# A hybrid four-mixer block on one core: fillers and single products moved in TensorE's written-out order, with the copies and waits that go with them

## The chip, the core and the metric

The kernel runs on one NeuronCore of a Trainium2 chip. The core has TensorE (matmuls, PE in the profile, with its weight loads as PEld), VectorE (DVE), ScalarE (ACT), GpSimd (POOL) and SyncE (SP), which here only issues transfers. The metric is the device time of one execution in microseconds (us).

## The reference, cut to what matters

One layer on 512 tokens and 16 learned meta tokens: a normalisation, one wide projection, four token mixers side by side, a gated sum of their projections, and a squared-ReLU MLP.

```
h = rms(x) * valid
z = h @ w_in                                    # split among the mixers and gates
y_sb  = stick_breaking_attention(aq, ak, av)    # cumulative sums of log(1 - sigmoid)
y_ret = silu(bg) * retention(bq, bk, bv)
r, decay, k, v, kk, a, g = rwkv7_project(c_in, ...)
y_rw  = rwkv7_mix(...)                          # state scan, group norm, bonus, times g
y_sw  = sliding_window_attention(dq, dk, dv)
x = x + (sum_i sigmoid(gate_i) * (y_i @ P_i)) @ w_o
x = x + squared_relu_mlp(rms(x), w_up, w_down)
```

The end of `rwkv7_mix`, per head of 64 channels, is what the change touches most:

```
mean, var of y over the head;  y = (y - mean) * rsqrt(var + eps) * ln_g + ln_b
y = (y + sum(r * k * r_k) * v) * g
```

## The kernel before, in words

Every engine has its own program, written out in one order, and semaphores tie them together. Dense products run at TensorE as three products of rounded halves (`h_hi*w_hi`, `h_lo*w_hi`, `h_hi*w_lo`; lines 1843 to 1845): ScalarE rounds a loaded weight tile to `w_hi` (line 932), GpSimd makes the rest `w_lo` (line 814) once `w_hi` is there. A dense job (24 such products) is cut into pieces, and `pieces(k)` in the mixers' code puts the next k pieces of the list there, as fillers, while other engines work on what TensorE needs next. The list of jobs has one order; a filler that is moved takes whichever piece is next at its new place. When a job's last piece is done, ScalarE copies its result out of PSUM (lines 1048, 1083, 1085) and then rounds the weight tile that takes the freed slot, inside its own `pieces`, at the same place of its own order.

The mixers come one after the other. **RWKV** goes through the meta tokens (block 0) and four blocks of 128 tokens, each two chunks of 64. A block's end is: `wz` products (2375), then for head groups g = 0 and 1 the products of the state (2390 to 2399), on which VectorE makes `rw_md` and `rw_ng` (1783 to 1786), then for each chunk the step of the state (2415), the outputs (2430, 2427 and 2437), and VectorE's new state `rw_q`: line 1797 reads PSUM, line 1799 adds two SBUF tiles. ScalarE copies the outputs (1331). The next block starts with transposes (2320) that wait for the last `rw_q`; ScalarE (1305, 1307) and VectorE (1724, 1726) copy them, and the products of line 2335 wait for these copies. Fillers per place stand in `RW_FILL`: `mn` lies between the two groups, `end` behind the second.

**RWKV's normalisation** runs over four tiles t of 128 channels. Per tile TensorE makes four float32 products: the head sum (2445), the bonus (2451), the gate g (2452) and the head sum of squares (2454). VectorE centres (1804), multiplies the bonus (1811), scales, shifts, adds (1815 to 1817), multiplies by the gate (1819: `yf_ready`), and forms `y_lo` (1824) behind ScalarE's `y_hi` (1355). TensorE waits for `yf_ready` of tile t - 1 before the bonus and gate of tile t, since the gate's bank is then free. Fillers: `RW_NORM_FILL`.

**Stick-breaking** has 8 heads. `sb_keys` copies the meta keys in 8 small copies on VectorE (1543); the next jobs of the list are the value projections, whose results VectorE takes out (1477, 1479). `sb_arg(h)` adds suffix sums to the scores: products with `sb_s_hi`, `sb_s_lo`, `sb_cs_hi`, `sb_cs_lo` (2083, 2087); `sb_cs_hi` is ScalarE's (1146), `sb_cs_lo` VectorE's (1576). ScalarE's exponentials (1151, 1153) wait for `z_arg`, and the next head's scores (2070) for these. **Sliding window** has 8 steps: scores (2226, 2233), VectorE reads them (1656, 1660), softmax, transposes (`sw_turn`, 2249 to 2252), output. `sw_turn(i)` waits for the probabilities of step i and until VectorE has read the scores of step i + 1.

The order of stages behind RWKV is the list in `run_after_rw`, which every engine walks with the functions it has.

Of the kernel before, what the change touches and what calls it, by code (L numbers as in the profile page):

```python
# [6 lines left out]
ALU = mybir.AluOpType  # L7
# [33 lines left out]

RW_FILL = [dict(tok=1, score=0, c1=[3, 1, 1, 1, 1], tu=[0, 1, 1, 2, 2], f=1, wz=1, mn=1, end=2)] + \
          [dict(tok=1, score=0, c1=[3, 1, 1, 1, 1, 1], tu=[0, 2, 2, 2, 2, 2], f=1, wz=1, mn=1, end=3)] * NB
RW_PREP_FILL = [4, 8]
RW_NORM_FILL = [2, 2, 2, 4]
SB_FILL = [(2, 0)] * 7 + [(2, 2)]
# [182 lines left out]
def build(nc, x, meta, weights, lora, consts, params, gain, out):  # L231
    with ExitStack() as ctx:
# [385 lines left out]
        def run_after_rw(pieces, jobs, f):  # L618


            def g(name, *a):
                if name in f:
                    f[name](*a)


            g("reload_early")
            g("sb_prep")
            g("sb_keys")
            g("sb_z", 0)
            jobs(2)  # L630
            g("sb_soft", 0)
            jobs(NB - 2)
            g("sb_meta", 0)
            jobs(NB + 2)
            g("sb_values")
            for h in range(SBH):
                g("sb_mask", h)
                g("sb_sums", h)
                pieces(SB_FILL[h][0])
                g("sb_arg", h)  # L640
                if h + 1 < SBH:
# [36 lines left out]
            g("sw_scores", 0)  # L678
            g("sw_probs", 0)
            for i in range(2 * NB):  # L680
                if i + 1 < 2 * NB:
                    g("sw_scores", i + 1)
                pieces(SW_FILL[i][0])
                g("sw_turn", i)
                if i + 1 < 2 * NB:
                    g("sw_probs", i + 1)
                pieces(SW_FILL[i][1])
                g("sw_out", i)
                g("sw_gate")
# [115 lines left out]
        def _(pool):  # L805
# [90 lines left out]
            for b in range(NB + 1):  # L896
                fill = RW_FILL[b]
                level_mask(b, 0)
                level_mask(b, 1)
                pieces(fill["tok"] + fill["score"])  # L900
                for l in range(levels_of[b]):
                    if 1 <= l < levels_of[b] - 1:
                        level_mask(b, l + 1)
                    pieces(fill["c1"][l] + fill["tu"][l])
                pieces(fill["f"] + fill["wz"] + fill["mn"] + fill["end"])
            pieces(sum(RW_NORM_FILL))
            run_after_rw(pieces, jobs, {
                "sb_prep": sb_prep, "sb_mask": sb_mask, "sb_amask": sb_amask,
# [5 lines left out]
        def _(act):  # L914
# [387 lines left out]
            for b, (n, c0) in enumerate(rw_blocks):  # L1302
# [26 lines left out]
                for ci, (_, col, _) in enumerate(chunks_of(b)):  # L1329
                    act.wait_ge(yy_done, 2 * (b - 1) + ci + 1)  # L1330
                    A(KR[:, :, 0, col:col + CH], four(pst[:, 6 + ci, 0:256]), ACT.Copy).then_inc(yy_copied, 1)

            loaded, in_window = [None], [False]

# [11 lines left out]
            post_square(0)  # L1346
            for t in range(4):
                act.wait_ge(postv_done, t + 1)
                link(A(post["rs"][:], pst[:, 7 - 4 * (t % 2), :], ACT.Ln, scale=1.0 / HD, bias=RW_LN_EPS))
                A(post["rs"][:], post["rs"][:], ACT.Exp, scale=-0.5).then_inc(postr_ready, 1)  # L1350
                if t < 3:
# [13 lines left out]
        def _(dve):  # L1365
# [434 lines left out]
                    dve.wait_ge(q_ready, c + 1)  # L1800

            def post_center(t):
                dve.wait_ge(post_done, 3 * t + 1)
                V.scalar_tensor_tensor(out=KR[:, t, 0, MB:L], in0=pst[:, 4 - 3 * (t % 2), :], scalar=-1.0 / HD,
                                       in1=KR[:, t, 0, MB:L], op0=ALU.mult, op1=ALU.add).then_inc(postc_ready, 1)

            post_center(0)
            for t in range(4):
                y = KR[:, t, 0, MB:L]
                dve.wait_ge(post_done, 3 * t + 2)  # L1810
                V.tensor_tensor(post["bon"][:], pst[:, 5, :], RV[:, t, MB:L], ALU.mult)
                if t < 3:
                    post_center(t + 1)
                dve.wait_ge(postr_ready, t + 1)
                link(V.tensor_tensor(y, y, post["rs"][:], ALU.mult))
                link(V.tensor_scalar(y, y, PAR("rw_ln_g", t), PAR("rw_ln_b", t), ALU.mult, ALU.add))
                link(V.tensor_tensor(y, y, post["bon"][:], ALU.add))
                dve.wait_ge(post_done, 3 * t + 3)
                V.tensor_tensor(y, y, pst[:, 6, :], ALU.mult).then_inc(yf_ready, 1)
                dve.wait_ge(yh_ready, t + 1)  # L1820
                if t == 0:
                    for i in range(2):
                        dve.wait_ge(spill_out[i], 16 * ((len(SPILL_NO) + 1 - i) // 2))
                V.tensor_tensor(y_lo[:, t, :], y, y_hi[:, t, :].bitcast(F32), ALU.subtract).then_inc(yl_ready, 1)

            run_after_rw(pieces, jobs, dict(
                sb_keys=sb_keys, sb_meta=sb_meta, sb_soft=sb_soft, sb_sums=sb_sums, sb_end=sb_end, ret_gate=ret_gate, ret_gate_low=ret_gate_low,
# [6 lines left out]
        def _(pe):  # L1834
# [240 lines left out]
            def sb_arg(h):  # L2075
# [35 lines left out]
                pe.wait_ge(cs_split, 2 * h + 1)  # L2111
                add(0, P, ones, sb_cs_hi[:, 0:SBW[1]])
                add(1, P, ones, sb_cs_hi[:, SBW[1]:])
                pe.wait_ge(s_lo, 2 * h + 2)
                add_own(1, 1)
                pe.wait_ge(cs_split, 2 * h + 2)
                add(0, P, ones, sb_cs_lo[:, 0:SBW[1]]).then_inc(z_arg, 1)
                add(1, P, ones, sb_cs_lo[:, SBW[1]:]).then_inc(z_arg, 1)
                for cs in (sb_cs_hi, sb_cs_lo):
                    last = add_meta(P, cs[:, 0:SBW[1]])  # L2120
# [186 lines left out]
            for b, (n, c0) in enumerate(rw_blocks):  # L2307
# [100 lines left out]
                for ci, (_, col, _) in enumerate(chunks):  # L2408
# [25 lines left out]
                    for t in range(4):  # L2434
                        for par_ in range(2):
                            r = slice(HD * par_, HD * par_ + HD)
                            last = M(pst[r, 6 + ci, CH * t:CH * t + CH], QQ[r, c % 2, t, :], KR[r, t, 1, col:col + CH],
                                     start=False, stop=True, skip_group_check=True)
                    last.then_inc(yy_done, 1)

            pe.wait_ge(yy_copied, 2 * NB)
            pe.wait_ge(par_ready, 5)
# [1 line left out]
            def post_sum(t):  # L2444
                M(pst[:, 4 - 3 * (t % 2), :], headsum, KR[:, t, 0, MB:L], start=True, stop=True).then_inc(post_done, 1)

            post_sum(0)
            for t in range(4):
                if t:
                    pe.wait_ge(yf_ready, t)  # L2450
                M(pst[:, 5, :], headsum, BON[:, t, MB:L], start=True, stop=True).then_inc(post_done, 1)
                M(pst[:, 6, :], g2[:, P * t:P * t + P], SG[:, MB:L], start=True, stop=True).then_inc(post_done, 1)
                pe.wait_ge(postq_ready, t + 1)
                M(pst[:, 7 - 4 * (t % 2), :], headsum, post["sq"][:], start=True, stop=True).then_inc(postv_done, 1)
                if t < 3:
                    post_sum(t + 1)
                pieces(RW_NORM_FILL[t])
            pe.wait_ge(yf_ready, 4)

            run_after_rw(pieces, jobs, dict(  # L2460
# [36 lines left out]
```

## Time and profile before

| | |
|---|---|
| runs of the kernel, us | 1204.44, 1203.28, 1204.14 (median 1204.14) |
| profiled execution, us | 1203.32, of which the span of instructions is 1201.6 |
| TensorE | busy 1175.7 us, 98% of the span |
| VectorE, ScalarE, GpSimd | 42%, 41%, 39% |
| granted TensorE clock | 9 or more tenths of full speed in every fortieth of the span, mean 1.000 |

A row of the trace gives the start in us from the span's first instruction, the length, engine, line, what is written and read, how many instructions the row stands for, and in brackets how long the engine had been idle before it and which instruction ended that. Starts of matmuls are recorded; their ends are modelled.

### The profile page before, as it was taken

The page shows a single profiled execution, that of the slowest core. Times are in us where ns is not written, and L with a number is a line of the kernel's source. Part 1 is how long each engine was busy: PE and PEld are TensorE (multiplying, and loading weights), DVE is VectorE, ACT ScalarE, POOL GpSimd, SP SyncE. Part 2 cuts the span into 40 slices and gives each one's busy share as a digit, 9 for nine tenths or more (in the row PEclk, how much of TensorE's full clock was granted, in tenths as well). Part 3 has the DMA queues.
Part 4 walks back from the last instruction along what each step waited for, and adds up shares of the span by engine and source line. Part 5 has one row for each costly group of instructions (what it writes and reads, how often), then busy time and mean ns, then how long its engine had stood idle before and what let it go on. Part 6 is the DMA issues. An engine that isn't in the chain of part 4 may idle for free.

```text
span 1201.6 us, 20666 instructions
## 1 busy us (share of the span) xinstructions
PE 1175.7 (98%) x8782; PEld 962.4 (80%) x8782; DVE 502.9 (42%) x994; ACT 489.8 (41%) x808; POOL 468.5 (39%) x288
## 2 busy tenths in 40 slices
PE   8999999999999899999999999999999999999998
PEld 7998877887788578667777787778888888888887
DVE  4799435454554553533362585272522000222000
ACT  6455323222323443776635634443643312243210
POOL 3443435325443125323342532353334544344541
PEclk9999999999999999999999999999999999999999
DMA  6222323222222142211522221242232323232330
GB/s 250 89 73 86 116 80 107 65 76 96 89 73 72 35 146 65 65 36 71 197 88 62 86 76 53 73 174 88 70 105 88 123 92 102 70 106 88 123 123 35
DMA packets 35998, 111.47 MB, mean 93 GB/s; under 512 B 4273, under 2 KB 9137, under 8 KB 35394
## 3 DMA queue, kind: packets, MB, share of 16 engines
q1 hardware_dynamic: 30288, 98.59, 24.5%
q10 hardware_dynamic: 5106, 11.43, 2.7%
q8 instruction: 70, 1.15, 0.4%
q0 software_dynamic: 512, 0.13, 0.1%
q14 instruction: 22, 0.18, 0.0%
HBM read 99.43 MB, written 9.04 MB: 90 GB/s over the span
## 4 chain that ended last, share of the span: by engine, by line
PE 82%; DVE 10%; ACT 5%; POOL 2%; issue 2%; DMA 0%; DVEq 0%; ACTq 0%
PE pst L1843 18%; PE pst L1845 17%; PE pst L1844 17%; PE pst L2019 5%; PE pst L2017 5%; PE pst L2018 5%; POOL w_lo L814 1%; PE pst L2358 1%; ACT w_hi L932 1%; PE pst L2350 1%; PE pst L2136 1%; PE pst L2083 1%; PE pst L2320 1%; PE pst L2335 1%; DVE cdif L1411 1%
## 5 line engine op out<-in xcount | busy, mean ns | idle before, releaser
L814 POOL TENSOR_TENSOR w_lo<-raw,w_hi 128x1024 fp32r<-128x1024 f32 x164 | 402.3, 2458 | 634.0 <-ACT w_hi L932 622.3
L1843 PE MATMUL pst<-h_hi,w_hi 128*128 128x512 f32 (+1 forms) x704 | 255.5, 363 | 1.3 <-DVE h_lo L1384 0.7
L1845 PE MATMUL pst<-h_hi,w_lo 128*128 128x512 f32 (+1 forms) x704 | 242.8, 345 | 0.0
L1844 PE MATMUL pst<-h_lo,w_hi 128*128 128x512 f32 (+1 forms) x704 | 242.5, 344 | 0.0
L932 ACT ACTIVATE w_hi<-raw 128x1024 fp32r<-128x1024 f32 x164 | 171.9, 1052 | 140.2 <-PE pst L2019 114.2
L1843 PEld LDWEIGHTS pst<-h_hi,w_hi 128*128 128x128 f32 x704 | 133.1, 189 | 25.4 <-issue 5.7
L1845 PEld LDWEIGHTS pst<-h_hi,w_lo 128*128 128x128 f32 x704 | 132.9, 189 | 15.9
L1844 PEld LDWEIGHTS pst<-h_lo,w_hi 128*128 128x128 f32 x704 | 133.2, 189 | 15.1 <-issue 2.2
L1843 PE MATMUL pst<-x_hi,w_hi 128*128 128x512 f32 (+1 forms) x272 | 102.6, 377 | 0.4 <-DVE x_lo L1715 0.4
L1844 PE MATMUL pst<-x_lo,w_hi 128*128 128x512 f32 (+1 forms) x272 | 102.4, 377 | 0.0
L1845 PE MATMUL pst<-x_hi,w_lo 128*128 128x512 f32 (+1 forms) x272 | 102.4, 376 | 0.0
L2017 PE MATMUL pst<-w_hi,u_hi 128*128 128x512 f32 x256 | 99.6, 389 | 0.0
L2018 PE MATMUL pst<-w_lo,u_hi 128*128 128x512 f32 x256 | 99.6, 389 | 0.0
L2019 PE MATMUL pst<-w_hi,u_lo 128*128 128x512 f32 x256 | 99.6, 389 | 0.0
L1502 DVE TENSOR_TENSOR usq<-ub 128x512 f32<-128x512 f32 x32 | 23.2, 725 | 121.3 <-ACT ub L1102 121.3
L1102 ACT ACTIVATE ub<-pst 128x512 f32<-128x512 f32 x32 | 19.1, 598 | 106.7 <-PE pst L1845 106.7
L1523 DVE TENSOR_TENSOR x<-pst,x 128x512 f32<-128x512 f32 x12 | 7.5, 684 | 124.0 <-PE pst L2019 124.0
L1843 PEld LDWEIGHTS pst<-x_hi,w_hi 128*128 128x128 f32 x272 | 51.2, 188 | 9.9 <-issue 0.6
L1845 PEld LDWEIGHTS pst<-x_hi,w_lo 128*128 128x128 f32 x272 | 51.2, 188 | 9.4
L1844 PEld LDWEIGHTS pst<-x_lo,w_hi 128*128 128x128 f32 x272 | 51.2, 188 | 9.3
L1048 ACT ACTIVATE stage<-pst 128x512 f32<-128x512 f32 (+5 forms) x31 | 17.0, 548 | 96.2 <-PE pst L1845 96.1
L2018 PEld LDWEIGHTS pst<-w_lo,u_hi 128*128 128x128 f32 x256 | 48.0, 188 | 10.0
(339 smaller groups left out, 2022.7 us busy)
## 6 DMA issues: line engine op xcount, KB each, us to landing
raw<-in_weights SPq DMA_DIRECT2D x164, 512.0 KB, 3.3
xt<-in_x SPq DMA_DIRECT2D x4, 512.0 KB, 5.0
wait_gate<-stage ACTq DMA_DIRECT2D x8, 256.0 KB, 2.7
gate_t<-wait_gate ACTq DMA_DIRECT2D x1, 2048.0 KB, 9.4
x<-in_x ACTq DMA_DIRECT2D x1, 2048.0 KB, 7.9
out<-x SPq DMA_DIRECT2D x7, 256.0 KB, 3.6
cst<-in_consts SPq DMA_DIRECT2D x1, 1524.0 KB, 10.7
wait_ret_g<-stage ACTq DMA_DIRECT2D x4, 256.0 KB, 3.0
```

Source lines behind the costliest of these rows:

```text
L814: nc.gpsimd.tensor_tensor(w_lo[:, u % W_SLOTS, :], raw[:, u % RAW_SLOTS, :], w_hi[:, u % W_SLOTS, :].bitcast(F32), ALU.subtract).then_inc( ...
L932: nc.scalar.activation(w_hi[:, u % W_SLOTS, :], raw[:, u % RAW_SLOTS, :], ACT.Copy)\
L1048: A(buf_in, src, func, scale=scale).then_inc(spill_copied, 1)
L1102: A(ub[:, i % 2, :], one, ACT.Relu).then_inc(job_out[kind], 1)
L1411: link(V.tensor_tensor(cdif[:], cbuf[:, i % 3, 0:L], cur, ALU.subtract))
L1502: link(V.tensor_tensor(q, r, r, ALU.mult))
L1843: M(out, lh, rh, start=(first and i == 0), stop=False)
L1844: M(out, lh, rl, start=False, stop=False)
L1845: last = M(out, ll, rh, start=False, stop=(final and i == len(terms) - 1))
L2017: M(o, u_hi[:, f, toks], w_hi[:, us, ws], start=(f == 0), stop=False)
L2018: M(o, u_hi[:, f, toks], w_lo[:, us, ws], start=False, stop=False)
L2019: last = M(o, u_lo[:, f, toks], w_hi[:, us, ws], start=False, stop=(f == FH - 1))
```

## The change

Six edits, no instruction added or taken away:

1. `RW_FILL`: the filler `mn` between the two head groups goes. In block 0 it is joined to `end`; in blocks 1 to 4 it stands as `after`, behind the last chunk's outputs. ScalarE and GpSimd follow.
2. Normalisation on TensorE: bonus, next head sum and first gate go in front; the gate of tiles 1 to 3 stands between the two halves of the filler, and only it waits for `yf_ready`. ScalarE waits for `yf_ready` before it overwrites its scale.
3. Normalisation on VectorE: `y_lo` of a tile stands behind the next tile's bonus and centring.
4. `sb_keys` goes behind the first two value jobs.
5. `sb_arg`: the first `sb_cs_lo` product goes ahead of the four `sb_s_lo` products of the second half.
6. Sliding window: of the two filler pieces of step 0 one goes ahead of the scores of step 1.

```diff
-          [dict(tok=1, score=0, c1=[3, 1, 1, 1, 1, 1], tu=[0, 2, 2, 2, 2, 2], f=1, wz=1, mn=1, end=3)] * NB
+          [dict(tok=1, score=0, c1=[3, 1, 1, 1, 1, 1], tu=[0, 2, 2, 2, 2, 2], f=1, wz=1, mn=0, end=3, after=1)] * NB
...
-            g("sb_keys")
             g("sb_z", 0)
             jobs(2)
+            g("sb_keys")
             g("sb_soft", 0)
...
+                if i == 0:
+                    pieces(1)
                 if i + 1 < 2 * NB:
                     g("sw_scores", i + 1)
-                pieces(SW_FILL[i][0])
+                pieces(SW_FILL[i][0] - (1 if i == 0 else 0))
...
             for t in range(4):
                 act.wait_ge(postv_done, t + 1)
+                if t:
+                    act.wait_ge(yf_ready, t)
...
                 if t < 3:
                     post_center(t + 1)
+                if t:
+                    post_low(t - 1)
                 dve.wait_ge(postr_ready, t + 1)
...
+                pe.wait_ge(cs_split, 2 * h + 2)
+                add(0, P, ones, sb_cs_lo[:, 0:SBW[1]]).then_inc(z_arg, 1)
                 pe.wait_ge(s_lo, 2 * h + 2)
                 add_own(1, 1)
-                pe.wait_ge(cs_split, 2 * h + 2)
-                add(0, P, ones, sb_cs_lo[:, 0:SBW[1]]).then_inc(z_arg, 1)
...
                     last.then_inc(yy_done, 1)
+                pieces(fill["after"])
...
+            post_sum(0)
+            post_bonus(0)
+            post_sum(1)
+            post_gate(0)
+            for t in range(4):
                 pe.wait_ge(postq_ready, t + 1)
                 M(pst[:, 7 - 4 * (t % 2), :], headsum, post["sq"][:], start=True, stop=True).then_inc(postv_done, 1)
-                if t < 3:
-                    post_sum(t + 1)
-                pieces(RW_NORM_FILL[t])
+                if t:
+                    post_bonus(t)
+                    if t < 3:
+                        post_sum(t + 1)
+                pieces(RW_NORM_FILL[t] // 2)
+                if t:
+                    post_gate(t)
+                pieces(RW_NORM_FILL[t] - RW_NORM_FILL[t] // 2)
```

TensorE's order at the end of block 4 and the start of the normalisation, before (`rw_kappa_r` holds the outputs and then y, `cst` the head-sum matrix, `rw_sig_g` and `lor` make the gate, `rwp_sq` are the squares):

```order
L2437 MATMUL pst<-rw_kappa_r,rw_q 64x64 x16
L2445 MATMUL pst<-rw_kappa_r,cst 128x512
L2451 MATMUL pst<-rw_bonus,cst 128x512
L2452 MATMUL pst<-rw_sig_g,lor 128x512
L2454 MATMUL pst<-rwp_sq,cst 128x512
L2445 MATMUL pst<-rw_kappa_r,cst 128x512
```

The same place now (line numbers of the changed kernel are up to 26 higher):

```order
L2450 MATMUL pst<-rw_kappa_r,rw_q 64x64 x16
L1856 MATMUL pst<-h_hi,w_hi 128x512
L1857 MATMUL pst<-h_lo,w_hi 128x512
L1858 MATMUL pst<-h_hi,w_lo 128x512
L1856 MATMUL pst<-h_hi,w_hi 128x512
L1857 MATMUL pst<-h_lo,w_hi 128x512
L1858 MATMUL pst<-h_hi,w_lo 128x512
L2459 MATMUL pst<-rw_kappa_r,cst 128x512
L2462 MATMUL pst<-rw_bonus,cst 128x512
L2459 MATMUL pst<-rw_kappa_r,cst 128x512
L2467 MATMUL pst<-rw_sig_g,lor 128x512
L2475 MATMUL pst<-rwp_sq,cst 128x512
```

One filler piece of six products now stands between the outputs and the first head sum, and the second head sum has moved ahead of the gate and the squares.

TensorE's order at tile 1 of the normalisation, before, from the last product of tile 0's filler to the first of tile 1's:

```order
L1845 MATMUL pst<-h_hi,w_lo 128x512
L2451 MATMUL pst<-rw_bonus,cst 128x512
L2452 MATMUL pst<-rw_sig_g,lor 128x512
L2454 MATMUL pst<-rwp_sq,cst 128x512
L2445 MATMUL pst<-rw_kappa_r,cst 128x512
L1843 MATMUL pst<-h_hi,w_hi 128x512
```

The same place now, through the first half of tile 1's filler:

```order
L1858 MATMUL pst<-h_hi,w_lo 128x512
L2475 MATMUL pst<-rwp_sq,cst 128x512
L2462 MATMUL pst<-rw_bonus,cst 128x512
L2459 MATMUL pst<-rw_kappa_r,cst 128x512
L1856 MATMUL pst<-h_hi,w_hi 128x512
L1857 MATMUL pst<-h_lo,w_hi 128x512
L1858 MATMUL pst<-h_hi,w_lo 128x512
L1856 MATMUL pst<-h_hi,w_hi 128x512
L1857 MATMUL pst<-h_lo,w_hi 128x512
L1858 MATMUL pst<-h_hi,w_lo 128x512
L2467 MATMUL pst<-rw_sig_g,lor 128x512
L1856 MATMUL pst<-h_hi,w_hi 128x512
```

The gate, which alone waits for `yf_ready` now, has moved behind one piece, and a tile has two groups of float32 products instead of one.

VectorE's order at the start of stick-breaking, before:

```order
L1824 TENSOR_TENSOR y_lo<-rw_kappa_r,y_hi 128x512
L1543 COPY sb_kmd<-sb_k 64x32 x8
L1477 COPY sb_vm<-pst 32x256
L1479 COPY sb_v<-pst 128x256
L1554 SCALAR_TENSOR_TENSOR sb_s<-pst,sb_e_118 128x512
```

And now:

```order
L1819 TENSOR_TENSOR y_lo<-rw_kappa_r,y_hi 128x512
L1484 COPY sb_vm<-pst 32x256
L1486 COPY sb_v<-pst 128x256
L1550 COPY sb_kmd<-sb_k 64x32 x8
L1561 SCALAR_TENSOR_TENSOR sb_s<-pst,sb_e_118 128x512
```

The copies out of the first two value jobs' banks have moved ahead of the eight key copies.

## Rows read from the trace of the kernel before

**Rows 1.** The page: busy time and share of the span, instructions.

```profile
PE 1175.7 (98%) x8782; PEld 962.4 (80%) x8782; DVE 502.9 (42%) x994; ACT 489.8 (41%) x808; POOL 468.5 (39%) x288
```

**Rows 2.** Waits of PE, whole span: us in total, times, longest us.

```profile
PE pst L2451 <- DVE rw_kappa_r L1819: 2.6, 3, 1.3
PE pst L2320 <- DVE rw_q L1799: 2.5, 3, 1.2
PE pst L2070 <- ACT sb_e L1151: 2.2, 7, 0.3
PE pst L1843 <- DVE sb_vm L1477: 1.6, 1, 1.6
...
PE pst L2226 <- DVE sw_scores L1660: 1.3, 1, 1.3
...
PE pst L2445 <- ACT rw_kappa_r L1331: 0.5, 1, 0.5
```

**Rows 3.** Timelines of ACT, POOL, DVE and PE at block 3's end.

```profile
333.75 0.60 ACT L1048 ACTIVATE stage<-pst 128x512 f32<-128x512 f32 x1 [5.59 <-PE pst L1845]
...
335.37 2.36 POOL L814 TENSOR_TENSOR w_lo<-raw,w_hi 128x1024 fp32r<-128x1024 f32 x1 [4.75 <-ACT w_hi L932]
...
336.33 1.68 DVE L1799 TENSOR_TENSOR rw_q<-rw_q,rw_ng 128x256 f32<-128x256 f32 x1
...
339.31 0.43 DVE L1799 TENSOR_TENSOR rw_q<-rw_q,rw_ng 128x256 f32<-128x256 f32 x1
...
338.06 0.68 PE L2415 MATMUL pst<-rw_q,rw_md 64*64 64x64 f32 x16 [0.52 <-DVE rw_q L1799]
```

**Rows 4.** Timelines of ACT and PE from block 2's end to block 3's start.

```profile
278.55 0.60 ACT L1048 ACTIVATE stage<-pst 128x512 f32<-128x512 f32 x1 [6.69 <-PE pst L1845]
...
280.00 1.05 ACT L932 ACTIVATE w_hi<-raw 128x1024 fp32r<-128x1024 f32 x1
...
284.12 0.59 ACT L1307 ACTIVATE rw_v_tok<-pst 128x512 f32<-128x512 f32 x1
...
282.96 0.41 PE L2320 MATMUL pst<-cst,rw_kappa_r 128*128 128x128 f32 x2 [1.18 <-DVE rw_q L1799]
...
286.22 0.67 PE L2335 MATMUL pst<-rw_kappa_r,rw_k 64*64 64x128 f32 x16
```

**Rows 5.** Timeline of PE in the normalisation, tiles 1 and 2.

```profile
407.27 1.02 PE L2454 MATMUL pst<-rwp_sq,cst 128*128 128x512 f32 x2
408.13 1.02 PE L2445 MATMUL pst<-rw_kappa_r,cst 128*128 128x512 f32 x2
...
409.22 0.39 PE L1844 MATMUL pst<-h_lo,w_hi 128*128 128x512 f32 x1
...
411.53 0.40 PE L1845 MATMUL pst<-h_hi,w_lo 128*128 128x512 f32 x1
413.24 1.12 PE L2451 MATMUL pst<-rw_bonus,cst 128*128 128x512 f32 x2 [1.32 <-DVE rw_kappa_r L1819]
```

**Rows 6.** Waits of PEld (weight loads), whole span.

```profile
PEld pst L2451 <- DVE rw_kappa_r L1819: 3.9, 3, 1.8
```

**Rows 7.** Timelines of DVE and POOL at the first value jobs.

```profile
433.99 4.03 DVE L1543 COPY sb_kmd<-sb_k 64x32 f32<-64x32 f32 x8 [0.63 <-POOL sb_kmd L821]
438.05 0.41 DVE L1477 COPY sb_vm<-pst 32x256 f32<-32x256 f32 x1
...
434.97 2.39 POOL L814 TENSOR_TENSOR w_lo<-raw,w_hi 128x1024 fp32r<-128x1024 f32 x1 [0.54 <-ACT w_hi L932]
```

**Rows 8.** Timelines of DVE and PE in the sums of head 1.

```profile
482.18 0.82 DVE L1576 TENSOR_TENSOR sb_cs_lo<-sb_cs,sb_cs_hi 128x640 fp32r<-128x640 f32 x1
...
482.49 0.63 PE L2083 MATMUL pst<-sb_s_lo,sb_mask_r 128*128 128x384 f32 x4
483.05 0.56 PE L2083 MATMUL pst<-sb_cs_lo,sb_mask_r 128*128 128x384 f32 x2
```

**Rows 9.** Timeline of PE at the first transposes of the sliding window.

```profile
682.88 0.30 PE L2249 MATMUL pst<-cst,sw_scores 128*128 128x128 f32 x1 [0.37 <-DVE sw_scores L1660]
```

More of the change, by code:

```diff
@@ L40 @@
 BRANCH_SB, BRANCH_RET, BRANCH_RW, BRANCH_SW = 0, 1, 2, 3
-RW_FILL = [dict(tok=1, score=0, c1=[3, 1, 1, 1, 1], tu=[0, 1, 1, 2, 2], f=1, wz=1, mn=1, end=2)] + \
-          [dict(tok=1, score=0, c1=[3, 1, 1, 1, 1, 1], tu=[0, 2, 2, 2, 2, 2], f=1, wz=1, mn=1, end=3)] * NB
+RW_FILL = [dict(tok=1, score=0, c1=[3, 1, 1, 1, 1], tu=[0, 1, 1, 2, 2], f=1, wz=1, mn=0, end=3, after=0)] + \
+          [dict(tok=1, score=0, c1=[3, 1, 1, 1, 1, 1], tu=[0, 2, 2, 2, 2, 2], f=1, wz=1, mn=0, end=3, after=1)] * NB
 RW_PREP_FILL = [4, 8]
@@ L581, in build @@
         YSW_STEPS = NB
+        POST_SUM, POST_BONUS, POST_GATE = [1, 3, 6, 9], [2, 5, 8, 11], [4, 7, 10, 12]
         rows_done = sem("rows_done")
@@ L904, in _ @@
                     pieces(fill["c1"][l] + fill["tu"][l])
-                pieces(fill["f"] + fill["wz"] + fill["mn"] + fill["end"])
+                pieces(fill["f"] + fill["wz"] + fill["mn"] + fill["end"] + fill["after"])
             pieces(sum(RW_NORM_FILL))
@@ L1802, in post_center, with post_low @@
             def post_center(t):
-                dve.wait_ge(post_done, 3 * t + 1)
+                dve.wait_ge(post_done, POST_SUM[t])
                 V.scalar_tensor_tensor(out=KR[:, t, 0, MB:L], in0=pst[:, 4 - 3 * (t % 2), :], scalar=-1.0 / HD,
                                        in1=KR[:, t, 0, MB:L], op0=ALU.mult, op1=ALU.add).then_inc(postc_ready, 1)
+            def post_low(t):
+                dve.wait_ge(yh_ready, t + 1)
+                if t == 0:
+                    for i in range(2):
+                        dve.wait_ge(spill_out[i], 16 * ((len(SPILL_NO) + 1 - i) // 2))
+                V.tensor_tensor(y_lo[:, t, :], KR[:, t, 0, MB:L], y_hi[:, t, :].bitcast(F32), ALU.subtract)\
+                    .then_inc(yl_ready, 1)
             post_center(0)
@@ L1817, in _ @@
                 link(V.tensor_tensor(y, y, post["bon"][:], ALU.add))
-                dve.wait_ge(post_done, 3 * t + 3)
+                dve.wait_ge(post_done, POST_GATE[t])
                 V.tensor_tensor(y, y, pst[:, 6, :], ALU.mult).then_inc(yf_ready, 1)
[L1820 to L1824, printed above, removed]
+            post_low(3)
             run_after_rw(pieces, jobs, dict(
@@ L2439, in _ @@
                     last.then_inc(yy_done, 1)
+                pieces(fill["after"])
             pe.wait_ge(yy_copied, 2 * NB)
@@ L2445, in post_sum, with post_bonus, post_gate @@
                 M(pst[:, 4 - 3 * (t % 2), :], headsum, KR[:, t, 0, MB:L], start=True, stop=True).then_inc(post_done, 1)
-            post_sum(0)
-            for t in range(4):
+            def post_bonus(t):
+                M(pst[:, 5, :], headsum, BON[:, t, MB:L], start=True, stop=True).then_inc(post_done, 1)
+            def post_gate(t):
                 if t:
                     pe.wait_ge(yf_ready, t)
-                M(pst[:, 5, :], headsum, BON[:, t, MB:L], start=True, stop=True).then_inc(post_done, 1)
                 M(pst[:, 6, :], g2[:, P * t:P * t + P], SG[:, MB:L], start=True, stop=True).then_inc(post_done, 1)
+            post_sum(0)
[3 more added lines that the diff above has]
+            for t in range(4):
                 pe.wait_ge(postq_ready, t + 1)
                 M(pst[:, 7 - 4 * (t % 2), :], headsum, post["sq"][:], start=True, stop=True).then_inc(postv_done, 1)
-                if t < 3:
-                    post_sum(t + 1)
-                pieces(RW_NORM_FILL[t])
+                if t:
[6 more added lines that the diff above has]
+                pieces(RW_NORM_FILL[t] - RW_NORM_FILL[t] // 2)
             pe.wait_ge(yf_ready, 4)
```

2 lines of the change are left out of this document (1 added, 1 removed).

## The prediction

> **What bounds the kernel now.** I read the page first. TensorE is busy for 1175.7 of the 1201.6 us of the span, the next engine for 42% [rows 1], so the idle time of TensorE is 1201.6 - 1175.7 = 25.9 us in all, and since the change adds no product, it can gain only from those 25.9. So the waits of TensorE come second, grouped by who waits for whom [rows 2]; six of them bear on the change. Third come the timelines around each, for what was late there and what would be late next [rows 3, 4, 5, 7, 8, 9]. The profiled execution took 1203.32 us, 0.82 less than the median of the runs, 1204.14; I make the sum on the first and give the time on the second. Runs of this kernel can tell some 0.2%, 2.4 us, from no change.
>
> **Edit 1, the filler behind the state's products.** It lengthens the step from block to block. The transposes (2320) wait three times for the last state of a block, 2.5 in all and 1.2 at most [rows 2]; one is the 1.18 at 282.96 [rows 4]. A piece is six filler products at 0.23 (ten steps between 409.22 and 411.53 take 2.31 [rows 5]), 1.38, more than the longest wait. So 2.5 go. At the end of block 4 the same piece covers the 0.5 for which the head sum (2445) waits for ScalarE's copies [rows 2]. In block 3 a third thing goes, by where the job now ends. Its result is copied at 333.75, GpSimd makes the next `w_lo` from 335.37 to 337.73, and VectorE's addition of the new state, which takes 0.43 at 339.31, takes 1.68 at 336.33 inside it; TensorE waits 0.52 for that [rows 3]. With a filler less ahead of the chunks the job of block 3 ends behind this addition. Gone: 2.5 + 0.5 + 0.52 = 3.5.
>
> What is late next: the moved piece makes jobs end at other places. In block 2 it ends a job, so ScalarE, which goes in order, does the copy of the result and two `w_hi` from 278.55 to 281.05 [rows 4] before the next block's token copies, which wait behind them; two of 0.59 make 1.1, and they are ready 2.5 + 1.1 = 3.6 behind the start of the job's copy. TensorE wants them 286.22 - 282.96 = 3.26 behind its transposes [rows 4], which start about 0.1 ahead of that copy. I take 0.45 of wait, and 0.15 for GpSimd's masks behind the two `w_lo`: 0.6 (bounds 0 and twice that). In block 4 the job now ends one piece ahead of the filler's end, as in block 3 before, so `w_lo` catches the first chunk's addition there: it costs 0.52 to 1.25 (1.68 - 0.43 [rows 3]); I take 0.7, nearer the row that TensorE's wait shows. Edit 1: 3.5 - 0.6 - 0.7 = **2.2** (bounds 3.5 - 1.2 - 1.25 = 1.0 and 3.5).
>
> **Edits 2 and 3, the normalisation.** The three waits of the bonus product for the gated y, 2.6 [rows 2], 1.32 of them at 413.24 [rows 5], are for a semaphore that now only the gate needs. It came 413.24 - 407.27 = 5.97 behind the squares of the tile before. Now from one tile's squares to the next tile's gate lie a whole tile (four float32 products at 0.86 [rows 5] and twelve filler products, some 6.3), three float32 products and a piece (4.0): 10.3. That is 4.3 of slack; even if a `w_lo` of 2.39 [rows 7] blocks `y_lo`, now ahead of the scaling on VectorE, 1.9 is left. So the stall goes. Against it, a tile has two groups of float32 products instead of one. From 407.27 to 411.92 (413.24 less the idle 1.32) are 4.65; two float32 products at 0.86 and twelve fillers at 0.231 make 4.49; 0.16 is left for one change of form and back [rows 5]. Three more: 0.5. ScalarE's new wait for `yf_ready` holds its Ln behind a value that comes 5.97 after squares, while the next Ln waits for squares 6.3 after: free. Edits 2 and 3: 2.6 - 0.5 = **2.1** (bounds 2.6 - 2 x 0.5 = 1.6, and 3.9 by the next rows).
>
> The weight loads show the same three stalls as 3.9 [rows 6], since loads are not spread by a pipeline as the products' rows are; by them the sum would be 1.3 more. I go by the starts of the products, from which the 1.32 is measured too. The Trainium skill, "Perfetto Trace Analysis", section "Identifying the Most-Contended Engine", holds busy time of matmuls to be a poor measure because they are pipelined, and looks at weight loads instead: by it the normalisation gives 3.4 and the whole 7.9 in place of 6.6.
>
> **Edit 4, the keys.** A filler waits 1.6 for VectorE to take the first value job out (1477) [rows 2]. VectorE does so at 438.05, behind eight small copies of 4.03, one of which lies in `w_lo` from 434.97 to 437.36 [rows 7]. Now 1477 goes first, at about 434, when its job is done, and the wait goes. The copies fall behind it, at 437.4 to 439.3 by the same `w_lo`, and the scores of the meta tokens, which read them, come more than two us later (an estimate from the two value jobs left of the list). Gain **1.7**, the 1.6 and the filler's start behind it (bounds 1.0, if the copies are partly waited for, and 1.9).
>
> **Edit 5, the sums.** `z_arg` of the first half comes earlier by the four `sb_s_lo` products, 0.56 from 482.49 to 483.05 [rows 8]. The next head's scores wait for the exponentials seven times, 2.2, 0.3 each [rows 2]. But `sb_cs_lo` is ready only at 482.18 + 0.82 = 483.00, while TensorE would be there at 482.49 [rows 8]: in head 1 and heads like it (the odd ones) it waits 0.51, with the four `sb_s_lo` products behind it in order, which covered this wait before. In the even heads VectorE is ahead. So four even heads gain 0.3 each, 1.2; of the odd ones the first three lose 0.51 - 0.3 = 0.2 each, and of this other waits take a part, and head 7, with no next scores, the rest: -0.6. Edit 5: **0.6** (bounds -1.9, if the odd heads lose 0.51 and the even ones gain nothing, and 2.2).
>
> **Edit 6, the sliding window.** The scores of step 1 wait 1.3 for VectorE [rows 2]. One piece ahead of them covers this. But the first transposes wait, at 682.88, for VectorE's reading of the scores of step 1 as well [rows 9], and VectorE's chain starts from step 0's scores, which do not move. The one piece left behind is done 1.3 earlier, and the same stall shows at 2249. **0** (bounds 0 and 1.3).
>
> **Sum.** 2.2 + 2.1 + 1.7 + 0.6 + 0 = 6.6: 1203.32 - 6.6 = 1196.7 on the profiled execution, 1197.5 on the median, 0.55% faster.
>
> **The rivals.** (a) The gate's wait comes back: ScalarE's and VectorE's chain is longer than a tile, since Ln waits for `yf_ready`, and the sums give nothing. For it: 5.97 of chain against 6.3 of a tile is near. Against it: 5.97 has the squares' place and the y_lo of before in it. Then 2.1 and 0.6 go, 3.9 stays: 1200.2. (b) No new waits in the blocks (3.5), and the normalisation by the weight loads (3.4): 3.5 + 3.4 + 1.7 + 0.6 = 9.2, 1194.9. For it: the token copies miss by less than half a us. (c) `w_lo` catches VectorE in new places. Rows 3 and 7 show an addition of two SBUF tiles and a small copy held until GpSimd's `w_lo` ends. The change moves `w_lo` in all blocks, and two more additions of 1.25 each, and the keys' copies still caught (1.3), make 6.6 - 2.5 - 1.3 = 2.8: 1201.3. The Trainium skill, "SBUF — State Buffer", section "Who interferes with whom", states this as a rule: VectorE with two SBUF inputs and a reading GpSimd share a port pair, one excludes the other, and whoever issues first holds it; by it an instruction that starts a little later than now can turn from 0.43 to 1.68, as both rows here show. (d) The other side: edit 5 turns against the kernel in all eight heads, since TensorE stands in order before `sb_cs_lo`, a two-input operation that `w_lo` can hold (0.82 can become 2). It decides from 6.0 / 8 = 0.75 a head; at 0.51 of wait and 0.4 for held copies, 0.9 a head, it is 7.2 - 6.0 = 1.2 slower, 1205.3. Against it: in the even heads `sb_cs_lo` is ready before TensorE comes. (e) An edit does not do what it says: edit 6 by my own reading, and that is in the sum.
>
> **Numbers.** Forecast 0.55, (a) 0.18, (b) 0.14, (c) 0.10, (d) 0.03. The forecast's own range is 1195.5 to 1199.5. The range 1194.8 to 1201.0 takes in (a) and most of (b) and leaves out (c), (d) and the end of (b), under 0.2. Slower by over 0.2% is 1206.5: (d) and beyond, 0.03; within it lie (c) in the greater part: 0.09; faster 0.88.
>
> **What would show it.** Right: the waits of 2320 and of the normalisation for `yf_ready`, and the one of 1843 for `sb_vm`, are gone; one of the token products (2335) on ScalarE's copies appears at block 3's start, about 0.45, one in block 4 on `rw_q`, about 0.7; 2249 waits 1.3 or more; products with `sb_cs_lo` wait about 0.5 in four heads. Edit 1 is wrong if a `w_lo` stands over a state's addition in other blocks; edits 2 and 3 if the gate waits; edit 5 if `sb_cs_lo` is waited for in even heads. The whole is wrong if these waits come and go as told and the span does not follow them.

## The result and the profile after

The changed kernel took 1193.04 us (median of 4 runs, 1192.89 to 1193.66) against 1203.84 of the kernel before: ratio 0.9911, 95% interval 0.9894 to 0.9928. It is 10.8 us faster; forecast were 6.6, and 1193.04 lies below the range of 1194.8 to 1201.0.

The page of the changed kernel: the busy time, as in [rows 1].

```profile
PE 1174.0 (98%) x8782; PEld 963.1 (81%) x8782; DVE 499.2 (42%) x994; ACT 491.0 (41%) x808; POOL 468.1 (39%) x288
```

The span is 1191.9 us, 9.7 shorter, while TensorE's busy time, 1175.7 before, shrank by 1.7. So by the page 8.0 of the 9.7 came out of idle time and 1.7 out of time that it calls busy. That second part was priced nowhere in the prediction, which held that the change "can gain only from those 25.9" us of idle time. (The first stretch of the program, which no edit touches, happened to be 0.7 longer in this profiled execution; without it the gain is 10.4.)

The waits of TensorE in the changed kernel (us in total, times, longest), which answer to [rows 2]:

```profile
PE pst L2096 <- DVE sb_cs_lo L1583: 1.6, 4, 0.4
PE pst L2262 <- DVE sw_scores L1667: 1.6, 1, 1.6
...
PE pst L2450 <- DVE rw_q L1806: 0.6, 1, 0.6
PE pst L2149 <- POOL sb_e L836: 0.5, 1, 0.5
...
PE pst L2348 <- ACT rw_v_tok L1311: 0.4, 1, 0.4
```

All six groups of waits in [rows 2] that the change aimed at are gone. Three new ones stand where the prediction put them: for the token copies 0.4 (0.45 foretold), for block 4's state 0.6 (0.7), for `sb_cs_lo` 0.4 in four heads (0.5). The one at the first transposes of the sliding window has grown from the 0.37 of [rows 9] to 1.6 (1.3 or more foretold). So these mechanisms were read rightly. What was lost by them was not.

The wait for GpSimd's masks (`sb_e`, 2149) is not new. It has shrunk, which the prediction did not foresee; in the kernel before it was

```profile
PE pst L2136 <- POOL sb_e L832: 1.1, 3, 0.7
```

To see the size of each, I measured stages in every kernel: from the start of a stage's first product to that of the next stage's first product, in the timeline of TensorE. Each stage holds the same number of products in all kernels below. For the normalisation these are, in the changed kernel:

```profile
394.08 1.02 PE L2459 MATMUL pst<-rw_kappa_r,cst 128*128 128x512 f32 x2
...
421.76 1.12 PE L2083 MATMUL pst<-sb_q,sb_k 64*128 64x512 f32 x2
```

and in the kernel before:

```profile
397.42 1.12 PE L2445 MATMUL pst<-rw_kappa_r,cst 128*128 128x512 f32 x2 [0.48 <-ACT rw_kappa_r L1331]
...
428.71 1.12 PE L2070 MATMUL pst<-sb_q,sb_k 64*128 64x512 f32 x2
```

27.68 us now, 31.29 before: 3.61 shorter. The table gives such differences to the kernel before, in us. "Blocks" are 0 to 4, "keys" reach from the first scores to the first suffix sums, "sums" from there to the sliding window's first scores (retention in it), "window" to the MLP's norm. The MLP behind it differs by 0.03 at most. The lead-in ahead of block 0, whose code is the same in all, takes 128.3 to 129.7 from one execution to another and is left out. Where no edit touches a stage, differences reach 0.11, but for the sums of copies_first (0.38, told there). The -0.11 of blocks_only in the normalisation belongs to edit 1: with its wait gone, the first head sum takes 1.02 in place of 1.12, as in the rows above.

| kernel | blocks | normalisation | keys | sums | window | together |
|---|---|---|---|---|---|---|
| changed | -4.05 | -3.61 | -1.90 | -0.90 | +0.06 | -10.4 |
| forecast | -2.2 | -2.1 | -1.7 | -0.6 | 0 | -6.6 |
| blocks_only | -4.05 | -0.11 | -0.02 | -0.11 | -0.01 | -4.3 |
| norm_only | -0.03 | -3.50 | -0.02 | -0.11 | 0.00 | -3.7 |
| late_edits | -0.02 | 0.00 | -1.93 | -0.95 | 0.00 | -2.9 |
| merge_only | -1.75 | -0.02 | -0.02 | -0.11 | 0.00 | -1.9 |
| group_back | -2.67 | -3.61 | -1.90 | -0.94 | -0.04 | -9.2 |
| low_early | -4.05 | -3.03 | -1.90 | -0.99 | +0.01 | -10.0 |
| sums_even | -4.06 | -3.61 | -1.90 | -1.49 | +0.01 | -11.1 |
| probs_later | -4.09 | -3.61 | -1.90 | -0.85 | -0.60 | -11.1 |
| copies_first | -3.76 | -3.51 | -1.90 | -0.52 | +0.06 | -9.6 |
| combined | -3.76 | -3.50 | -1.90 | -1.23 | -0.63 | -11.0 |
| after_again | -4.05 | -3.61 | -1.90 | -0.99 | +0.01 | -10.5 |
| best | -4.45 | -3.50 | -1.90 | -1.20 | -0.56 | -11.6 |

### The profile page after: what moved, and what is told of

Same layout as the page of the kernel before. It is cut to its first block, busy times and chain, and to the rows that moved or that the text cites. A ratio compares the mean times of both kernels' runs of the same rounds, so it can differ in the third digit from the quotient of the medians.

```text
span 1191.9 us, 20669 instructions
## 1 busy us (share of the span) xinstructions
PE 1174.0 (98%) x8782; PEld 963.1 (81%) x8782; DVE 499.2 (42%) x994; ACT 491.0 (41%) x808; POOL 468.1 (39%) x288
## 4 chain that ended last, share of the span: by engine, by line
PE 83%; DVE 8%; ACT 4%; POOL 2%; issue 2%; DMA 0%; DVEq 0%; ACTq 0%
PE pst L1856 19%; PE pst L1858 18%; PE pst L1857 17%; PE pst L2032 5%; PE pst L2031 5%; PE pst L2030 5%; POOL w_lo L818 1%; PE pst L2371 1%; ACT w_hi L936 1%; PE pst L2363 1%; PE pst L2096 1%; PE pst L2149 1%; PE pst L2348 1%; PE pst L2333 1%; DVE cdif L1418 1%
## 5 line engine op out<-in xcount | busy, mean ns | idle before, releaser
L1856 PEld LDWEIGHTS pst<-h_hi,w_hi 128*128 128x128 f32 x704 | 133.4, 189 | 25.9 <-issue 5.4
L2030 PEld LDWEIGHTS pst<-w_hi,u_hi 128*128 128x128 f32 x256 | 48.1, 188 | 10.0
```

What stands on the lines that cost most here:

```text
L1856: M(out, lh, rh, start=(first and i == 0), stop=False)
L2030: M(o, u_hi[:, f, toks], w_hi[:, us, ws], start=(f == 0), stop=False)
```

## The experiments

My theory (S in the expectations): the mechanisms hold, and a stall costs what the starts of the products show, which is more than its idle row; terms add. Its rivals: the idle rows are right and the rest of the gain came from elsewhere (I), or the edits help one another (N). The first three kernels do one part each. S took its numbers for them from the trace of the changed kernel, so they test whether the parts add and stay in their stages rather than the sizes afresh.

**blocks_only**: edit 1 alone on the kernel before.

```diff
-          [dict(tok=1, score=0, c1=[3, 1, 1, 1, 1, 1], tu=[0, 2, 2, 2, 2, 2], f=1, wz=1, mn=1, end=3)] * NB
+          [dict(tok=1, score=0, c1=[3, 1, 1, 1, 1, 1], tu=[0, 2, 2, 2, 2, 2], f=1, wz=1, mn=0, end=3, after=1)] * NB
...
                     last.then_inc(yy_done, 1)
+                pieces(fill["after"])
```

> Edit 1 alone on the kernel before. Theory S (a stall costs what the starts of the products show, idle row and the tail of the product ahead of it; terms add): the three stalls of 2320 give 0.85 + 1.37 + 0.86 = 3.1, that of the head sum 0.7, that of 2415 in block 3 0.7, pieces that are joined 0.14 each in four blocks 0.6, less new waits of 0.5 and 0.85: 3.7 to 4.0 us faster, all of it between the first block and the normalisation. Rival I (idle rows, as in the prediction): 2.2 faster there. Rival N (the edits only work together): clearly under 2.

Measured: ratio 0.9962 (0.9949 to 0.9976), 1199.83 us. By the stages the blocks are 4.05 shorter, and 0.11 lies at the head sum. I (2.2) and N fall. S is near, but its 0.14 for a joined piece is not what merge_only then showed.

**norm_only**: edits 2 and 3 alone on the kernel before (their part of the diff).

> Edits 2 and 3 alone on the kernel before. Theory S: the three steps into the bonus product are 3.1 longer than a step behind a filler (0.81 + 1.49 + 0.80), the second passes behind them 0.3 more, further groups of float32 products cost nothing: 3.4 to 3.7 faster. Rival I: 2.6 of idle rows less 0.5 for three more groups, 2.1 faster. Rival N: under 2, since block 4's end still stalls ahead of it.

Measured: ratio 0.9970 (0.9959 to 0.9981), 1200.76 us; the stage is 3.50 shorter, which neither I (2.1) nor N (under 2) allows.

**late_edits**: edits 4, 5 and 6 alone on the kernel before.

> Edits 4, 5 and 6 alone on the kernel before; their stages lie apart, so the trace gives each. Theory S: keys 1.9, sums 0.9, sliding window 0: 2.8 faster. Rival I: 1.7 + 0.6 + 0 = 2.3 faster. Rival N: under 1.5.

Measured: ratio 0.9968 (0.9956 to 0.9981), 1200.71 us; keys 1.93, sums 0.95, window 0.00. The stages of the three kernels together give 4.3 + 3.7 + 2.9 = 10.9, the change as a whole 10.4: the terms add within 0.1 a stage, but for the sums (0.27). In no stage does the whole give more than its parts, so N falls.

**merge_only**: the piece between the head groups goes to the filler behind the second group, on the kernel before; none goes behind the outputs.

```diff
-          [dict(tok=1, score=0, c1=[3, 1, 1, 1, 1, 1], tu=[0, 2, 2, 2, 2, 2], f=1, wz=1, mn=1, end=3)] * NB
+          [dict(tok=1, score=0, c1=[3, 1, 1, 1, 1, 1], tu=[0, 2, 2, 2, 2, 2], f=1, wz=1, mn=0, end=4)] * NB
```

> The filler between the head groups goes to the one behind the second group, in every block, and none goes behind the outputs. Theory S: one group of filler products fewer in each block gives 0.14 a block, 0.6 to 0.7 in all; the stalls of 2320 stay as they were (2.5 in the idle rows), that of 2415 (0.5) may go or come with the place where a job ends: 0.6 to 1.4 faster. Rival I: no term for joined pieces: 0 to 0.5 faster.

Measured: ratio 0.9977 (0.9968 to 0.9986), 1201.67 us. The blocks are shorter by 0.38, 0.33, 0.36, 0.30 and 0.38, together 1.75, more than I expected. The three waits of 2320 still add to 2.5. Since 0.30 to 0.38 come in each block and no wait goes with them (that of 2415 in block 3 stays at 0.5), the group itself has a price.

**group_back**: the other side of it, on the changed kernel.

```diff
-          [dict(tok=1, score=0, c1=[3, 1, 1, 1, 1, 1], tu=[0, 2, 2, 2, 2, 2], f=1, wz=1, mn=0, end=3, after=1)] * NB
+          [dict(tok=1, score=0, c1=[3, 1, 1, 1, 1, 1], tu=[0, 2, 2, 2, 2, 2], f=1, wz=1, mn=1, end=2, after=1)] * NB
```

> The changed kernel with a filler piece between the two head groups again, taken from the filler behind the second group; the piece behind the outputs stays. Theory G (a group of filler products costs some 0.35 of TensorE's time wherever it stands, as merge_only showed from the other side): 4 blocks by 0.35, 1.4 slower in blocks 1 to 4, with no new wait in the rows. Rival I: only waits cost, 0, or what a new wait shows, since two pieces cover VectorE's work in place of three.

Measured: one run, 1194.24 us; the blocks are 1.38 longer than in the changed kernel, 0.33 to 0.37 in each of the four. The timeline of TensorE around the added group in block 2 shows where (lines 2403 to 2412 are the state's products, eight to a row):

```profile
270.17 0.30 PE L2409 MATMUL pst<-rw_v_tok,rw_k_tok 64*64 64x64 f32 x8
270.29 0.30 PE L2412 MATMUL pst<-rw_wz,rw_b_tok 64*64 64x64 f32 x8
270.51 0.50 PE L1856 MATMUL pst<-h_hi,w_hi 128*128 128x512 f32 x1
270.85 0.39 PE L1857 MATMUL pst<-h_lo,w_hi 128*128 128x512 f32 x1
271.07 0.40 PE L1858 MATMUL pst<-h_hi,w_lo 128*128 128x512 f32 x1
...
271.78 0.39 PE L1858 MATMUL pst<-h_hi,w_lo 128*128 128x512 f32 x1
272.10 0.34 PE L2403 MATMUL pst<-rw_scores,rw_wz 64*64 64x64 f32 x8
272.26 0.30 PE L2406 MATMUL pst<-rw_b_tok,rw_wz 64*64 64x64 f32 x8
```

No idle time stands at any of these rows. But the step from the last eight of the state's products into the group, 270.29 to 270.51, is 0.22, where eight such products otherwise take 0.12 (270.17 to 270.29), and the first filler product takes 0.34 instead of the 0.23 of [rows 5]. That is 0.21 of the 0.35 on the way in. On the way out the last filler takes 0.32 (271.78 to 272.10) and the next eight small products 0.16 instead of 0.12: the other 0.14, with rounding. The page counts it as busy. So Theory G holds at this place, which merge_only and group_back show from two sides, but not "wherever it stands": behind the outputs a group costs 0.2 (below).

**low_early**: the changed kernel without edit 3.

```diff
-                if t:
-                    post_low(t - 1)
...
                 V.tensor_tensor(y, y, pst[:, 6, :], ALU.mult).then_inc(yf_ready, 1)
-            post_low(3)
+                post_low(t)
```

> The changed kernel without edit 3: VectorE makes y_lo of a tile right behind the gated y of the same tile, and so waits for ScalarE's y_hi. By the prediction's slack of 4.3 us at the gate: 0, edit 2 alone takes the stalls away. Rival: VectorE stands waiting for y_hi, which ScalarE makes behind a job's copies, and the gate or the squares wait 0.5 or more in some tile.

Measured: one run, 1193.70 us; the normalisation is 0.58 longer. My slack was wrong here, though not at the gate. Timelines of VectorE, GpSimd and TensorE:

```profile
403.06 2.46 DVE L1819 TENSOR_TENSOR y_lo<-rw_kappa_r,y_hi 128x512 fp32r<-128x512 f32 x1 [0.84 <-ACT y_hi L1362]
...
406.05 0.68 DVE L1811 SCALAR_TENSOR_TENSOR rw_kappa_r<-pst,rw_kappa_r 128x512 f32<-128x512 f32 x1
...
402.59 2.38 POOL L818 TENSOR_TENSOR w_lo<-raw,w_hi 128x1024 fp32r<-128x1024 f32 x1 [11.33 <-ACT w_hi L936]
...
406.75 0.39 PE L1856 MATMUL pst<-h_hi,w_lo 128*128 128x512 f32 x1
407.44 1.12 PE L2473 MATMUL pst<-rwp_sq,cst 128*128 128x512 f32 x2 [0.30 <-ACT rwp_sq L1349]
```

`y_lo`, a difference of two SBUF tiles, stood 0.84 waiting for `y_hi`, began inside a `w_lo` and then lasted 2.46 instead of the 0.69 that such a row takes where no `w_lo` runs. The bonus and the centring (1811) stand behind it, the squares behind that, and TensorE waits 0.30 for the squares, the wait that the rival named, if a shorter one. The stage lost 0.58: the step from the last filler product to the squares is 407.44 - 406.75 = 0.69 instead of 0.23, which is 0.46, and the second of the two passes as which a float32 product is recorded comes 0.1 late, as behind other waits of this stage. This is the rule of the Trainium skill, "SBUF — State Buffer", section "Who interferes with whom": an instruction of VectorE with two SBUF inputs contends with a reading GpSimd. The trace agrees, at 2.46. So edit 3 is worth 0.58 of the 3.61, by the place of one instruction. It does not free `y_lo` of `w_lo`: in the changed kernel the same one begins at 404.52, later in its `w_lo` (402.96 to 405.35), and lasts 1.39, but the centring is done by then and nothing that TensorE waits for soon stands behind it. The kernel before had such a hold too, at the same tile,

```profile
406.94 2.42 DVE L1824 TENSOR_TENSOR y_lo<-rw_kappa_r,y_hi 128x512 fp32r<-128x512 f32 x1 [1.54 <-ACT y_hi L1355]
```

and the stall after it is the longest of the three, the 1.32 of [rows 5] against 0.64 and 0.63. The prediction counted that hold in its 5.97 without seeing it.

The other four ask what is left, each on the changed kernel. **sums_even**: edit 5 in the even heads alone.

```diff
-                pe.wait_ge(cs_split, 2 * h + 2)
-                add(0, P, ones, sb_cs_lo[:, 0:SBW[1]]).then_inc(z_arg, 1)
+                if h % 2 == 0:
+                    pe.wait_ge(cs_split, 2 * h + 2)
+                    add(0, P, ones, sb_cs_lo[:, 0:SBW[1]]).then_inc(z_arg, 1)
                 pe.wait_ge(s_lo, 2 * h + 2)
                 add_own(1, 1)
+                if h % 2:
+                    pe.wait_ge(cs_split, 2 * h + 2)
+                    add(0, P, ones, sb_cs_lo[:, 0:SBW[1]]).then_inc(z_arg, 1)
```

> The changed kernel with edit 5 in the even heads alone (the odd heads have the order of before). Theory S (in the odd heads the wait for sb_cs_lo costs 0.56 from start to start, the next head's scores would cost 0.38): the four waits for sb_cs_lo (1.6 in the idle rows) go, three waits of the scores 2070/2083 of 0.3 come back, the stage of the sums is 1.0 to 1.2 shorter than in the changed kernel. Rival: sb_cs_lo is waited for in any order, since VectorE is late there: the stage is no shorter.

Measured: one run, 1192.14 us; the stage is 0.59 shorter. The four waits for `sb_cs_lo` are gone and three for the exponentials are back, as expected, but a third wait grew again, that of the outputs for GpSimd's masks: 0.5 in one place in the changed kernel, and now

```profile
PE pst L2153 <- POOL sb_e L836: 1.0, 3, 0.7
PE pst L2083 <- ACT sb_e L1155: 0.9, 3, 0.3
```

By the starts of the products 0.52 of the 0.59 come in head 7, which has no next scores. The three other odd heads win 0.05 each at most: most of what the wait for `sb_cs_lo` frees, 0.16 to 0.18, goes back at the masks.

**probs_later**: the probabilities of step 0 behind the scores of step 1.

```diff
-            g("sw_probs", 0)
...
                     g("sw_scores", i + 1)
+                if i == 0:
+                    g("sw_probs", 0)
```

> The changed kernel with the probabilities of step 0 of the sliding window behind the reading of the scores of step 1 on VectorE (and the exponentials behind the filler piece on ScalarE). Theory V (the first transposes wait for VectorE's chain, which idles 2.0 between the maxima and the probabilities): the reading goes into this gap, the wait of the transposes, 1.56, falls to 0.4 to 0.7, 0.9 to 1.2 faster. Rival: the probabilities come as much later as the scores come earlier, 0.

Measured: one run, 1192.01 us; the window is 0.66 shorter, and 0.9 of the wait of 1.56 is left. VectorE now reads the scores while ScalarE makes the exponentials, but takes the maxima of step 1 along (1674 to 1677), and these run past the exponentials' end at 669.66. Timelines of VectorE and ScalarE in that kernel:

```profile
668.50 0.35 DVE L1668 TENSOR_TENSOR sw_scores<-pst,cst 128x64 f32<-128x64 f32 x2
668.89 0.82 DVE L1674 TENSOR_REDUCE sw_stats<-sw_scores 128x4 f32<-128x640 f32 x1
...
670.22 0.15 DVE L1683 TENSOR_TENSOR sw_stats<-sw_stats 128x4 f32<-128x4 f32 x1
...
669.47 0.19 ACT L1239 ACTIVATION_READ_ACCUMULATOR sw_scores<-sw_scores,sw_stats 128x1 f32 x1
```

**copies_first**: ScalarE does its part of the piece behind the outputs after the next block's token copies, and block 4 has `end=4, after=0`.

```diff
                 A(VT[0:n, :], pst[0:n, 5, :], ACT.Copy).then_inc(tok_act, 1)
+                if b:
+                    pieces(RW_FILL[b - 1]["after"])
...
-                pieces(fill["after"])
+                if b == NB:
+                    pieces(fill["after"])
```

> The changed kernel with ScalarE's work for the piece behind the outputs put behind the next block's token copies, and in block 4 that piece given to the filler behind the second group. Theory S: the wait of 2348 in block 3 (0.41 idle, 0.48 from start to start) goes, and in block 4 the wait for rw_q (0.63 idle, 0.85) and a filler group (0.2) go, the head sum's wait for ScalarE's copies (0.48 idle, 0.67) comes back: 0.8 to 0.9 faster. Rival: the job's copy, now later, holds up a filler product, which gives back 0.5 or more.

Measured: one run, 1193.44 us. By the stages it is 0.7 slower than the changed kernel, where 0.8 to 0.9 faster was expected. Block 4 won 0.4, as expected. Block 3 lost 0.71: the wait for the token copies is gone, but GpSimd now begins its two `w_lo` (4.74) at 283.11 instead of 282.69 and reaches the level masks `rw_m` 0.43 later, while TensorE comes earlier. In its timelines:

```profile
283.11 4.74 POOL L819 TENSOR_TENSOR w_lo<-raw,w_hi 128x1024 fp32r<-128x1024 f32 x2 [10.35 <-ACT w_hi L937]
287.81 3.16 POOL L896 TENSOR_TENSOR rw_m<-rw_scores,cst 128x256 f32<-128x256 f32 x4
...
290.16 0.46 PE L2367 MATMUL pst<-rw_t,rw_m 64*64 64x64 f32 x16 [0.68 <-POOL rw_m L896]
291.03 0.46 PE L2367 MATMUL pst<-rw_t,rw_m 64*64 64x64 f32 x16 [0.41 <-POOL rw_m L896]
```

The sums lost 0.38 too, nearly all of it at the first product of retention, at a wait that is in no other kernel's rows of PE: for a reload, 0.3.

```profile
PE pst L2175 <- DMA ret_vm<-wait_ret_sw_vm: 0.3, 1, 0.3
```

**combined**: the three together.

> The three edits before this one together. Theory S: terms add, 1.1 + 1.0 + 0.85, some 3 faster than the changed kernel, 0.988 to 0.989 of the kernel before. Rival I, idle rows: 0.7 + 0.9 + 0.6, some 2.2. Rival N: under 1.

Measured: ratio 0.9902 (0.9885 to 0.9918), 1192.08 us; by the stages 0.6 less than the changed kernel, so S (some 3) and I (some 2.2) fall and N (under 1) holds. The other two gave 1.25 alone; copies_first took back 0.4 of that in the blocks and the normalisation, and the sums lost 0.2 to 0.3 at the reload.

**after_again** and **best**, on one chip:

> The changed kernel once more, beside the next ones on the same chip: 0.989 to 0.992 of the kernel before. The sum of the three parts run alone (4.0 + 3.6 + 2.8 by the stages of the traces) is 10.4 if terms add, 0.9914.

> The changed kernel with edit 5 in the even heads alone, the probabilities of step 0 behind the scores of step 1, and block 4's piece given to the filler behind the second group (without ScalarE's other order, which cost 0.7 in block 3). Theory S, terms of the single runs: 0.6 + 0.65 + 0.4 less 0.1 in the normalisation: 1.5 faster than the changed kernel, 0.990 of the kernel before. Rival N: what is given in one stage is taken in another, as combined had it (0.4 in place of 1.2 by the stages).

Measured: after_again 0.9907 (0.9890 to 0.9923), 1193.28 us; best 0.9895 (0.9881 to 0.9910), 1191.74 us. The intervals overlap, but they are to the kernel before; of the four runs of each, the slowest of best (1192.26) is ahead of the fastest of after_again (1192.81). The stages put best 1.1 ahead, of 1.5 expected: in the sums 0.2 is left of 0.6. What is missing there against sums_even lies at the same product of retention: the step from the filler ahead into it is 0.54 in best and 0.23 in sums_even, and the weight loads' wait for the reload is 0.6 against 0.2. TensorE has come to where that transfer sets the time. I take best as the fastest version here, by about 0.1%.

## Why the prediction was wrong

**Direction and mechanisms of the waits held**: each wait named went, and each new wait came, at its place and near its size. **The sizes of three terms failed**, and with them the first step, that only idle time could be gained.

1. *Normalisation, 2.1 forecast, 3.61 measured.* The step that failed is "I go by the starts of the products, from which the 1.32 is measured too". It is not: an idle row begins at the modelled end of the product ahead. In [rows 5] that product starts at 411.53 and is shown 0.40 long; the waiting one starts at 413.24. The step is 1.71. In the changed kernel the same step, from the last filler product into a float32 product, is 405.11 - 404.87 = 0.24. So the wait cost 1.47 where the row says 1.32, and its second pass 0.1 more. That shows in the length of the row, 1.12 for the two passes behind a wait [rows 5], 1.02 for the others of this stage. The three stalls cost 3.1 from start to start and 0.3 in second passes, 3.4 where I had 2.6. The weight loads' 3.9 [rows 6] was the nearer measure, though too long by 0.5. The Trainium skill, "Perfetto Trace Analysis", section "Identifying the Most-Contended Engine", takes weight loads in place of the busy time of matmuls, which are pipelined, to judge how close TensorE is to its roofline. It gives no price for a wait; that use was mine, and the trace bears it out only so far.
2. *The same term's cost, 0.5 for three more groups of float32 products.* It is nothing. The timeline of the changed kernel around a gate that stands alone:

```profile
404.87 0.40 PE L1858 MATMUL pst<-h_hi,w_lo 128*128 128x512 f32 x1
405.11 1.02 PE L2467 MATMUL pst<-rw_sig_g,lor 128*128 128x512 f32 x2
405.56 0.79 PE L1856 MATMUL pst<-h_hi,w_hi 128*128 128x512 f32 x1
406.19 0.39 PE L1857 MATMUL pst<-h_lo,w_hi 128*128 128x512 f32 x1
406.42 0.39 PE L1858 MATMUL pst<-h_hi,w_lo 128*128 128x512 f32 x1
```

   From 405.11 to 406.42 are 1.31: 0.86 for the gate and two filler steps of 0.23 make 1.32. My 0.16 was the tail of term 1 again: 411.92, where I ended the stretch, is the modelled end of the last filler (411.53 + 0.40), and that is 0.17 behind the 0.23 of its step. So the same tail was left out of the gain and then counted as a cost. One more reading was wrong without effect: the slack of 4.3 holds for the gates of tiles 2 and 3, but ahead of tile 1's gate lie 7.6 from tile 0's squares (397.51 to 405.11), not 10.3, since three of tile 0's products had moved in front.
3. *Blocks, 2.2 forecast, 4.05 measured.* The gain of 3.5 was again idle rows: from start to start 2320 gives 0.85 + 1.37 + 0.86, the head sum 0.67 and 2415 0.69, in all 4.4. The new waits cost 0.48 and 0.84, so 1.3, as forecast (0.6 + 0.7). What was missing altogether is the place of the filler itself: a group between the state's 64x64 products costs 0.35 a block, so taking it away gives 1.75 in five blocks (merge_only). A group behind the outputs costs less, since 4.4 + 1.75 - 1.3 - 4.05 leaves 0.8, or 0.2 a block. The timeline of the changed kernel at block 2's end agrees:

```profile
279.36 0.51 PE L1856 MATMUL pst<-h_hi,w_hi 128*128 128x512 f32 x1
279.71 0.39 PE L1857 MATMUL pst<-h_lo,w_hi 128*128 128x512 f32 x1
...
280.64 0.39 PE L1858 MATMUL pst<-h_hi,w_lo 128*128 128x512 f32 x1
280.87 0.60 PE L2333 MATMUL pst<-cst,rw_kappa_r 128*128 128x128 f32 x4
```

   The first filler takes 0.35 instead of 0.23, as in group_back, and the last goes into the transposes in 0.23: the way in is paid, the way out is not.

*Keys, 1.7, measured 1.90*: the mechanism as told. *Sums, 0.6, measured 0.90*: the waits for `sb_cs_lo` came in the four odd heads alone, 0.40 each, and by the starts of the products the even heads gave 0.31 to 0.38 each, the first three odd ones lost 0.17 each and head 7 lost 0.52. That makes 0.4; 0.47 more came from the shorter waits for GpSimd's masks, which I had not priced. So the nearness of 0.6 to 0.90 is in part luck. *Window, 0, measured +0.06*: the stall moved, as told.

Of the rivals, (b) had nearly the time, 1194.9. Its 3.4 for the normalisation came near; its 3.5 for the blocks is not the cause, since it took the new waits away, and they are there. (a) fell, since the gate waits nowhere. (c) costs TensorE time in one place, block 4 (the addition of the state takes 1.78 at 390.14), where it was in the sum. A `w_lo` stands over an addition in block 3 as well (0.94 at 335.10), the sign set against edit 1, but nothing waits for it there. (d) fell with the even heads, which do not wait.

## What to carry to other kernels

Price a stall of TensorE by the step between the starts of two products less the step that the same pair takes without a wait; the idle row lacks the tail of the product ahead, some 0.15 to 0.2 us for each stall priced here. Count how many groups a filler is cut into: with 64x64 products on both sides a group cost 0.35 us with no idle time in any row, with them on one side 0.2, beside float32 products of 128x512 nothing. And before work is moved, see whose queue it makes later: ScalarE's weight tiles, 0.4 us later, cost more at GpSimd's masks than the wait that they freed.

## What the runs showed of the hardware that was not expected

Changing from the state's 64x64 products to the fillers (128x512) costs 0.21 us and changing back some 0.14 (group_back), while the change from a filler to a float32 product of 128x512 and back costs nothing (1.31 against 1.32). What makes the difference, the part of the array that a product uses or its width, no run separates. In the normalisation the float32 product behind a wait is slow as well, 1.12 against 1.02; a wait is not all there is to it, since the first scores take 1.12 with no idle time ahead of them (421.76). And a `y_lo` that begins inside GpSimd's `w_lo` ends some 0.55 us behind its end, whether it began at 403.06 (low_early, 2.46) or at 404.52 (changed kernel, 1.39).
